# A decoder layer on 8 cores: 384 key positions for attention, low parts on the vector engine, queries in plain fp32

## The diff under test

- A core no longer owns 64 tokens in a row. It owns, of a block of 128 tokens, those of two residues modulo 4, and the host places these and the positions with the same residues in the second half of the window, the others in the first half. The first 128 places of the window are then seen by no query of attention, so keys, scores, weights and values are computed for 384 places instead of 512. The mLSTM part still uses 512.
- Convolution and the running gate rows need the tokens in order, so ScalarE writes them back in order (and a copy of the projection for the convolution, which before was read from the PSUM bank), and the results are put into placed order again.
- All low parts that GpSimd made are made on VectorE, between its other steps. The order of loads changes with them.
- The output gate projection (OM) comes ahead of the attention values (VA).
- The queries use plain fp32 with the weights stationary, so that they come out turned: no high and low parts of the first query weights or of the normalised tokens, and no turning matmuls.
- Half of the mLSTM part of the output projection moves behind the attention sums. The slots of the tiles and of the query weights in memory are rearranged.

```diff
+SEEN = slice(P, S)
+KEYS = S - P
+KC = KEYS // P
...
-XM, QA, KA, VM, VA, OM = range(6)
-SEGMENT_COLUMNS = (3, 0, 1, 4, 2, 5)
+XM, QA, KA, VM, OM, VA = range(6)
+SEGMENT_COLUMNS = (3, 0, 1, 4, 5, 2)
...
+            sp.wait_ge(xm_half, 1)
+            load_piece(KA, 0)
             sp.dma_start(cst[:], consts).then_inc(const_in, 16)
             sp.dma_start(rows_sb[:], rows).then_inc(rows_in, 16)
-            sp.dma_start(wmq[:], w_mq).then_inc(small_in, 16)
-            sp.dma_start(wmkT[:], w_mkT).then_inc(small_in, 16)
-            sp.dma_start(mhg[:], mh_g.to_broadcast([T, W])).then_inc(small_in, 16)
+            sp.wait_ge(xm_done, MH)
+            load_piece(KA, 1)
+            sp.dma_start(wmq[:], w_mq).then_inc(mq_in, 16)
+            sp.dma_start(wmkT[:], w_mkT).then_inc(mq_in, 16)
+            sp.wait_ge(q_done, 1)
+            load_piece(VM, 0)
+            load_piece(VM, 1)
             sp.dma_start(mask_sb[:], masks).then_inc(mask_in, 16)
-            for seg in range(KA, OM + 1):
-                for half in range(2):
-                    sp.wait_ge(*((xm_half, 1) if (seg, half) == (KA, 0) else segment_used[seg - 2]))
-                    load_piece(seg, half)
-                if seg == KA:
-                    sp.dma_start(xd[:], x_own).then_inc(xd_in, 16)
-                if seg == VA:
-                    sp.wait_ge(xc_ready, MH)
-                    sp.dma_start(wo_m[:], w_out[:, HALF_K:KD, :]).then_inc(wo_m_in, 16)
+            sp.dma_start(mhg[:], mh_g.to_broadcast([T, W])).then_inc(mhg_in, 16)
+            sp.dma_start(xd[:], x_own).then_inc(xd_in, 16)
+            sp.wait_ge(k_done, PAIRS)
+            load_piece(OM, 0)
+            load_piece(OM, 1)
+            sp.wait_ge(xc_ready, MH)
+            sp.dma_start(wo_m[:], w_out[:, HALF_K:KD, :]).then_inc(wo_m_in, 16)
+            sp.wait_ge(vm_done, NC_)
+            load_piece(VA, 0)
+            load_piece(VA, 1)
...
             def wide(banks, seg, blocks, signal):
                 for k in range(KD):
                     need_weights(seg, k)
                     for j in blocks:
-                        ins = three(banks[j][:], weights(seg, k, slice(j * P, (j + 1) * P)),
-                                    (x_hi[:, k, :], x_lo[:, k, :]), False, k == 0, k == KD - 1)
+                        ins = three(banks[j][:, 0:KEYS], weights(seg, k, slice(j * P, (j + 1) * P)),
+                                    (x_hi[:, k, SEEN], x_lo[:, k, SEEN]), False, k == 0, k == KD - 1)
...
-            pe.wait_ge(conv_done, 2)
+            pe.wait_ge(tap_done, 2)
             wide(pb, KA, (0, 1), k_done)
             pe.wait_ge(const_in, 16)
             pe.wait_ge(q_copied, 1)
             for p in range(PAIRS):
                 ins = mm(qb[2][:, p * T:(p + 1) * T], qrow[:, p * P:(p + 1) * P], fold, start=True, stop=True)
             ins.then_inc(qT_done, 1)
-            for j in range(2, PAIRS):
-                pe.wait_ge(conv_done, j + 1)
-                wide(pb, KA, (j,), k_done)
+            pe.wait_ge(tap_done, PAIRS)
+            wide(pb, KA, (2, 3), k_done)
...
+                tall(pb[(c + 1) % 2][:], VA, slice((c + 1) * P, (c + 2) * P), va_done,
+                     turn_outputs if c == KC - 1 else None)
...
+            pe.wait_ge(vm_copied, NC_ - 1)
+            stacked(pb[0][:], xo_hl, segment_parts(OM), o_done)
             turn_weights(3)
-            values(0)
...
-            values(1)
-            stacked(qb[1][:], xo_hl, segment_parts(OM), o_done)
-            values(2)
-            values(3)
+            for c in range(KC):
+                values(c)
...
+            pe.wait_ge(va_copied, KC)
             for p in range(PAIRS):
-                for c in range(NC_):
+                for c in range(KC):
                     ins = mm(turned_banks[p][:, 0:P], va[:, c, p * P:(p + 1) * P], pT[p][:, c, :],
-                             start=c == 0, stop=c == NC_ - 1)
+                             start=c == 0, stop=c == KC - 1)
...
+            def query(g, j, ks):
+                for k in ks:
+                    for side in range(2):
+                        first = (2 * j + side) * P
+                        ins = mm(side_banks[j][side][:, 0:T], wqs[g][:, k, first:first + P], h1T[:, k, :],
+                                 start=k == 0, stop=k == KD - 1)
+                if k == KD - 1:
+                    ins.then_inc(qry_done, 1)
...
+            def score(g, j):
+                pe.wait_ge(qryT_copied, 2 * g + j + 1)
+                if 2 * g + j >= 1:
+                    pe.wait_ge(sc_copied, 2 * g + j)
+                else:
+                    pe.wait_ge(keys_in, 16)
+                for side in range(2):
+                    ins = mm(score_bank[:, side * P:(side + 1) * P], qryT[:, j, side, :],
+                             keys[:, 4 * g + 2 * j + side, :], start=True, stop=True)
+                ins.then_inc(sc_done, 1)
             def key_scores(g, j):
                 if g and j == 0:
                     pe.wait_ge(wq_in[g], 16)
-                    pe.wait_ge(h1T_copied, 2)
-                rows_used = T if g else P
-                def turn(j):
-                    pe.wait_ge(qry_copied, 2 * g + j + 1)
-                    if 2 * g + j >= 1:
-                        pe.wait_ge(qryT_copied, 2 * g + j)
-                    for side in range(2):
-                        ins = mm(turn_bank[:, side * P:(side + 1) * P], qry[0:rows_used, j, side, :],
-                                 fold2[0:rows_used, :], start=True, stop=True)
-                    ins.then_inc(qryT_done, 1)
-                def score(j):
-                    pe.wait_ge(qryT_copied, 2 * g + j + 1)
-                    if 2 * g + j >= 1:
-                        pe.wait_ge(sc_copied, 2 * g + j)
-                    else:
-                        pe.wait_ge(keys_in, 16)
-                    for side in range(2):
-                        ins = mm(score_bank[:, side * P:(side + 1) * P], qryT[:, j, side, :],
-                                 keys[:, 4 * g + 2 * j + side, :], start=True, stop=True)
-                    ins.then_inc(sc_done, 1)
                 if g:
-                    pe.wait_ge(qry_copied, 2 * g - 1 + j)
-                cols = slice(j * 2 * P, (j + 1) * 2 * P)
-                for k in range(KD):
-                    if j == 1 and k == 3:
-                        turn(0)
-                    if j == 1 and k == 6:
-                        score(0)
-                    if g:
-                        ins = mm(qry_banks[j][0:T, 0:2 * P], h1T[:, k, :], wqs[g][:, k, cols],
-                                 start=k == 0, stop=k == KD - 1)
-                        continue
-                    pe.wait_ge(h1T_lo_ready, k // HALF_K + 1)
-                    pe.wait_ge(wq_lo_ready, k // 2 + 1)
-                    for part in (wq_hi, wq_lo):
-                        ins = mm(qry_banks[j][:, 0:2 * P], h1T_hl[:, k, :], part[:, k, cols],
-                                 start=k == 0 and part is wq_hi, stop=k == KD - 1 and part is wq_lo)
-                ins.then_inc(qry_done, 1)
-                if j == 1:
-                    turn(1)
-                    score(1)
+                    pe.wait_ge(qryT_copied, 2 * g + j - 1)
+                if j == 0:
+                    query(g, 0, range(KD))
+                else:
+                    query(g, 1, range(HALF_K - 1))
+                    score(g, 0)
+                    query(g, 1, range(HALF_K - 1, KD))
+                    score(g, 1)
...
+            turn_h1(0)
+            pe.wait_ge(wq_first_in, 16)
+            pe.wait_ge(h1T_copied, 1)
+            query(0, 0, range(2))
+            turn_h1(1)
+            query(0, 0, range(2, HALF_K))
+            pe.wait_ge(wq_in[0], 16)
+            pe.wait_ge(h1T_copied, 2)
+            query(0, 0, range(HALF_K, KD))
...
+            high_part(KA, 0)
+            high_part(KA, 1)
+            act.wait_ge(conv_in, 32)
             for h in range(MH):
                 act.wait_ge(xm_done, h + 1)
-                run(cy[:, h, :], pb[h][:], ACT.Identity, scale=conv_sb[:, h, TAPS - 1:TAPS],
-                    bias=conv_sb[:, h, TAPS:TAPS + 1]).then_inc(tap_done, 1)
+                run(in_rows(cy[:, h, :]), in_order(pb[h][:]), ACT.Identity, scale=conv_sb[:, h, TAPS - 1:TAPS],
+                    bias=conv_sb[:, h, TAPS:TAPS + 1])
+                run(in_rows(xm[:, h, :]), in_order(pb[h][:]), ACT.Copy).then_inc(tap_done, 1)
...
+            def copy_query(g, j):
                 act.wait_ge(qry_done, 2 * g + j + 1)
-                n = T if g else P
-                run(qry[0:n, j].rearrange("p s c -> p (s c)"), (pb[2], pb[3])[j][0:n, 0:2 * P],
-                    ACT.Copy).then_inc(qry_copied, 1)
-                if j == 1:
-                    copy_turned_query(g, 1)
-            def copy_turned_query(g, i):
-                act.wait_ge(qryT_done, 2 * g + i + 1)
```

(152 more changed lines are left out.)

199 lines of the change are left out of this document (87 added, 112 removed).

## The computation

```python
def _token_mixing(h, w_in, conv_w, conv_b, w_mq, w_mk, b_igate, b_fgate, mh_norm_g, w_out):
    proj = h @ w_in
    q_a, k_a, v_a, x_m, v_m, o_m, gates = jnp.split(proj, SPLIT_POINTS, axis=-1)
    # causal attention, 8 heads x 64, (window, dilation) = (128, 1), (512, 4), (2048, 16)
    attn = _dilated_attention(q_a, k_a, v_a)
    # causal conv of 4 taps, silu, q and k from it, 4 heads x 128, gated decay over all earlier tokens
    mlstm = _mlstm_mixer(x_m, v_m, o_m, gates, conv_w, conv_b, w_mq, w_mk, b_igate, b_fgate, mh_norm_g)
    return jnp.concatenate([attn, mlstm], axis=-1) @ w_out

def _peer(h, w_query, sub_keys, w_down, w_up):
    qry = (xt @ w_query).reshape(T, 8, 2, 128)
    sc = jnp.einsum('thpc,hpkc->thpk', qry, sub_keys)
    # per head: top 16 of each side, then the top 16 of the 256 sums
    # 128 experts a token, each a row of w_down and a row of w_up
    a = gelu(jnp.einsum('tkd,td->tk', w_down[ib], xb)) * softmax(best)
    return jnp.einsum('tk,tkd->td', a, w_up[ib])

h = _layer_norm(ALPHA * x + _token_mixing(x, ...), ln1_g, ln1_b)
h = _layer_norm(ALPHA * h + _peer(h, ...), ln2_g, ln2_b)
```

## The kernel as it stood

| what | before |
|---|---|
| time, median of 3 runs | 373.73 us (373.23 to 375.44) |
| time of the profiled execution | 373.79 us |
| its span on the slowest core (the other cores) | 372.0 us (366.3 to 369.6) |
| PE busy | 308.3 us, 83% |
| DVE busy | 229.2 us, 62% |
| ACT busy | 112.6 us, 30% |
| POOL busy | 133.0 us, 36% |
| DMA | 99.60 MB, mean 268 GB/s |
| of these the gathers | 67.11 MB |

### Its profile

The page is one execution under the profiler, slowest core; times in us unless marked ns, Lnnn a source line. Parts: engine busy times, 40 slices in busy tenths (PEclk is TensorE's granted clock), DMA queues, the critical chain, the costliest instruction groups (busy, mean ns, idle before and its releaser), DMA issues.

```text
span 372.0 us, 3409 instructions; the slowest of 8 cores (366.3 to 372.0 us)
## 1 busy us (share of the span) xinstructions
PE 308.3 (83%) x1119; PEld 175.6 (47%) x1119; DVE 229.2 (62%) x546; ACT 112.6 (30%) x216; POOL 133.0 (36%) x97
## 2 busy tenths in 40 slices
PE   8999999999999997885984977799886497566562
PEld 7887887887988884752321422133421122111110
DVE  2558998235144457499978159954178946555465
ACT  4657682443346753224000140004110003000001
POOL 1002866260183736170361333433243343334000
PEclk9989999999999998998796999889999989999998
DMA  8997710940894199989999999999999999999961
GB/s 209 323 307 225 236 60 18 286 150 0 250 270 159 45 290 328 288 249 321 336 337 343 342 342 343 340 346 320 330 333 343 344 339 339 348 337 344 314 250 28
DMA packets 15121, 99.60 MB, mean 268 GB/s; under 512 B 1852, under 2 KB 2108, under 8 KB 4736
## 3 DMA queue, kind: packets, MB, share of 16 engines
q0 software_dynamic: 9360, 67.11, 53.1%
q1 hardware_dynamic: 5744, 32.27, 28.8%
HBM read 99.12 MB, written 0.26 MB: 267 GB/s over the span
## 4 chain that ended last, share of the span: by engine, by line
PE 53%; DVE 19%; DMA 18%; issue 6%; ACT 2%; POOL 0%; DVEq 0%; POOLq 0%
PE proj L357 23%; DMA tile<-in_experts,eidx 18%; PE small L646 11%; DVE xd L1170 4%; PE small L411 3%; PE proj L620 3%; PE small L393 2%; PE proj L626 1%; DVE adiag L1178 1%; DVE h L1060 1%; PE small L514 1%; PE small L445 1%; PE small L606 1%; PE small L595 1%; DVE eq L1098 1%
## 5 line engine op out<-in xcount | busy, mean ns | idle before, releaser
L646 PE MATMUL small<-tile,adiag 128*64 128x512 f32 x256 | 125.3, 637 | 49.4 <-DVE adiag L1178 49.3
L1237 POOL DMA_INDIRECT tile<-in_experts,eidx x63 | 69.2, 1099 | 124.9 <-PE small L646 109.3
L1170 DVE CUSTOM_DVE_ANT_0 xd<-tile,h 128x1024 f32<-128x1024 f32 x64 | 78.4, 1225 | 35.0 <-DMA tile<-in_experts,eidx 33.7
L646 PEld LDWEIGHTS small<-tile,adiag 128*64 128x64 f32 x256 | 34.2, 145 | 138.8 <-DVE adiag L1178 82.6
L1214 POOL TENSOR_TENSOR lo<-raw,hi 128x1024 fp32r<-128x1024 f32 x16 | 40.8, 2575 | 48.3 <-ACT hi L685 48.3
L868 ACT ACTIVATE gel<-dots 128x1 f32<-128x1 f32 x64 | 12.7, 202 | 135.0 <-DVE dots L1170 134.9
L1178 DVE TENSOR_SCALAR adiag<-cst,gel,gate 128x64 f32<-128x64 f32 x64 | 22.4, 350 | 31.9 <-ACT gel L868 31.6
L357 PE MATMUL proj<-hi,x_hi 128*128 128x512 f32 x64 | 26.6, 415 | 0.0
L357 PE MATMUL proj<-x_hi,hi 128*128 128x512 f32 x64 | 26.0, 407 | 0.0
L357 PE MATMUL proj<-x_lo,hi 128*128 128x512 f32 x64 | 25.8, 403 | 0.0
L357 PE MATMUL proj<-x_hi,lo 128*128 128x512 f32 x64 | 25.8, 403 | 0.0
(11 more groups left out here) (228 smaller groups left out, 421.8 us busy)
## 6 DMA issues: line engine op xcount, KB each, us to landing
raw<-in_w_in SPq DMA_DIRECT2D x10, 1024.0 KB, 9.6
wo_m<-in_w_out SPq DMA_DIRECT2D x1, 2048.0 KB, 15.4
wo_a<-in_w_out SPq DMA_DIRECT2D x1, 2048.0 KB, 14.2
wq_first<-in_w_query SPq DMA_DIRECT2D x2, 1024.0 KB, 8.0
wq_b<-in_w_query SPq DMA_DIRECT2D x1, 2048.0 KB, 16.1
wq_c<-in_w_query SPq DMA_DIRECT2D x1, 2048.0 KB, 21.4
wq_d<-in_w_query SPq DMA_DIRECT2D x1, 2048.0 KB, 27.3
x_raw<-in_xT SPq DMA_DIRECT2D x3, 512.0 KB, 9.4
```

Source lines behind the costliest of these rows:

```text
L646: ins = mm(acc_banks[i][0:T, :], adiag[n % DIAGS][:], tile[n % SLOTS][:, 1, i * 512:(i + 1) * 512], start=False, stop=n == TILES - 1)
L1170: v.tensor_tensor_reduce(out=xd[:], in0=tile[n % SLOTS][:, 0, :], in1=h1[:], scale=1.0, scalar=0.0, op0=ALU.mult, op1=ALU.add, accum_out=d ...
L1237: nc.gpsimd.indirect_dma_start(tile[n % SLOTS][:].rearrange("p a d -> p (a d)"), None, experts, bass.IndirectOffsetOnAxis(eidx[:, n // TOP ...
```

## Timing with the edit

Change in run time: -0.62%.

With the change the kernel takes 373.44 us (median of 20 runs, 370.27 to 376.82), before it 374.81 us (20 runs, 373.11 to 377.11). The ratio is 0.9938, with a 95% interval of 0.9911 to 0.9966: a gain of 0.6%, where about 4% was forecast (the medians of all runs give 0.9963). The profiled execution took 370.27 us, its slowest core 368.5 us.

A forecast was written before the change was run, and what follows sets the result against it. TensorE was taken to bound the kernel up to the first query, and transfers from the query weights on. Savings of 18 us and some 3 us of new waits gave 373.7 - 18 + 3 = 359 us, range 352 to 367 us.

The forecast's parts named there:

- Keys and values lose a quarter: TensorE up to the first query: a quarter fewer key columns saves 5.7 us, one of four value blocks (5.49 us) falls away.
- GpSimd's subtractions slow VectorE: Layer norm and gate rows: contention with GpSimd goes, taking 2.5 us and some 8 us off the path before.
- The gate rows pay for the low parts: VectorE ahead of the gate rows: low parts of keys and mLSTM values, some 10 us, eat the 8 us won.
- TensorE waits some 3 us for low parts of the output gate: Ahead of the second weights: VectorE makes four output gate low parts, and TensorE waits some 3 us.
- the sum: Whole kernel: 18 us of savings against 3 us of added TensorE waits, 373.7 - 18 + 3 = 359 us.
- Plain queries save 3 us more: Query stage: plain matmuls replace 22 split ones (4.25 us), the turning and the splitting, saving 3 us.
- both terms together: Queries and layer norm: plain queries save 3 us, and the layer norm without GpSimd's contention 2.5 us.
- The stage of transfers keeps its length and only starts earlier: From the query weights on: transfers set the pace (DMA share 0.99), bytes stay, so same length, starting when values are done.
- The strongest opposite case: VectorE: gate rows stay slow, some 19 us of low parts unhidden, about 375 us; chance of over 1% slower 0.04.

## Afterwards

### Why the prediction was wrong

The forecast was 359 us (352 to 367), a gain of 15 us; measured were 373.44 us against 374.81 us. The way was right, the size was not.

**The main cause.** On some cores TensorE's clock falls to 1.2 GHz around the layer norm, and with the new query matmuls it does not come back while they run. These matmuls are narrow: plain fp32, weights stationary, 64 columns moving. They keep TensorE busy with hardly a gap, and still the clock stayed down for 41.0 us on three of eight cores of the profiled execution. With the clock down the first tiles are weighed later, their slots come free later, and the transfers, which set the pace there, stand idle: of the time from 146 to 340 us 11.4 to 13.7 us on these cores, 4.0 to 7.3 us on the others, and 2.1 to 3.6 us before the change. From the first gathered byte to the last of the last gather but one passed 206.2 to 208.4 us on these cores, 200.8 to 202.3 us on the others. The kernel's time is that of its slowest core, and in each of 20 runs that was one with a mean clock below 0.92 (medians 370.2 against 363.1 us).

Shown by taking it away: with two idle wide matmuls in the waits none of 24 profiled cores lost the clock at the first queries, and the kernel took 367.03 us, 0.9877 of the time before (0.985 to 0.9905). With the old order of the tiles in both, the kernel took 373.53 us without the two matmuls and 365.77 us with them. The new queries put alone into the kernel before made it slower, 378.52 to 381.20 us against 372.58 us.

What is left open is why the falls became frequent. The kernel before ran one such wide matmul between the two halves of the turned tokens, and the change dropped it; the run with the new queries alone had dropped it too, and the run with the old queries put back had it again. A kernel with the new queries and that one matmul was not run. How a fall ends does not hang on this: with the narrow queries it lasted to the tiles on 11 of 11 profiled cores (41.0 to 47.8 us), with the old ones it was over in 3.4 to 6.8 us on three of three. The format alone does not keep the clock down, as it came back during the tiles' matmuls, which are plain fp32 with 512 columns moving; the number of columns and which operand is stationary are not told apart.

The Trainium skill, page "TensorE: Matmul & The Clock Gate", section "What's actually happening", says that the slow state is the default and that activity of the engine releases it. With the old query matmuls, 256 columns wide, the runs agree (a fall at 133.7 us was over after 6.8 us); with the narrow ones they do not, if busy time counts as activity: 8.00 of 8.00 us busy, and the clock at 0.50.

Step by step:

- *Keys and values lose a quarter, 5.7 and 5.5 us.* Right. The first half of the keys went from 11.77 to 8.33 us, the second from 10.99 to 8.38 us, and one of four blocks of values (5.49 us) is gone.
- *GpSimd's subtractions slow VectorE; without them 8 us fall from the gate rows, 2.5 us from the layer norm.* Right in kind. Gate rows went from 2.75 to 0.68 us and the scans from 3.3 to 1.21 us, six rows together from 17.7 to 5.2 us, and the layer norm step from 2.07 to 0.76 us. The gate rows pay for the low parts: VectorE was busy for 229.2 us before and 230.6 us after, and did not become the bound.
- *TensorE waits some 3 us for low parts of the output gate.* Right: 2.97 to 2.98 us of idle time ahead of the second turned weights on every core. What it did not count is that on five of the eight cores the clock fell for 3.4 us there as well: the turning of the tokens begins 7.6 to 8.8 us earlier on four of these five (10.1 us on the fifth), and 9.9 to 10.9 us earlier on the three without this fall. By the sum it was 12 us.
- *Plain queries save 3 us more, with the layer norm 5.5 us.* Wrong. From the first turning of tokens to the first search for the eight largest scores a core needs 8.2 us before and 7.6 us after at full clock, 11 to 11.6 us at half. With the query part alone in the kernel before, both terms together gave 1.3 us at full clock, 4.2 us less than the forecast. The search began 8.4 us earlier (medians of eight cores, 149.9 and 141.5 us), where the sum said 15 us.
- *The stage of transfers keeps its length and only starts earlier.* Wrong, and this is the step that failed. It holds only while TensorE and VectorE free the slots in time. The stage grew by some 7 to 9 us on the cores whose clock was down. It grew by about 2 us on the others, because the change also moved half of a query group behind the eighth tile: on ScalarE the activation of the next tile stands behind it, VectorE waits (10.39 us on core 5), and the transfers idle at 210 to 214 us (share 0.27). With the old order and the two wide matmuls this gap was gone (share 0.97), and the kernel took 365.77 us, against 371.78 us before the change and 367.03 us with the wide matmuls alone, all on one chip.

The strongest opposite case, that low parts on VectorE would lie open on the path (375 us), did not happen. The danger was TensorE's clock, which the prediction took as given, although in the kernel before the clock of one core had already fallen there, for 3.4 us at 146.8 us. With both repairs, the two wide matmuls and the old order of tiles, the kernel gained 6.0 us on its chip (371.78 to 365.77 us), not 15. Of the 9 us that are missing, about 7 us are missing at the first search already (8.0 us earlier instead of 15, medians of 141.9 and 149.9 us): 4.2 us in the queries and the layer norm by the run with the query part alone, 1.1 us for the two wide matmuls, and the rest may be the clock that falls behind the wait of 2.98 us. What is missing after that agrees with the stretch of gathers on the slowest cores, still 2 to 3 us longer than before. I have not split it further.

### What to carry to other kernels

Look at the clock and the span of every core, not of one: a change that leaves half of the cores 5 us faster can leave the slowest nearly where it was. Where matmuls become narrow, check in the windows that the clock comes back behind each wait, and fill short waits ahead of them with wide matmuls that nobody reads; here two of them, which cost 1.1 us, bought 7.8 us (373.53 against 365.77 us on one chip, with the old order of tiles in both). A rewrite should not drop such fillers unnoticed, as the change did with one. And a stage that is bound by transfers keeps its length only as long as the slots are freed in time, so each step moved into it belongs on the list of costs.

### What the runs showed of the hardware

- A TensorE that is busy 8.00 of 8.00 us with fp32 matmuls of 64 moving columns can stay at 1.2 GHz: on 11 of 11 profiled cores that lost the clock at the first of them, it stayed down through all of them and into the wide matmuls of the first tiles, 41.0 to 47.8 us. The same matmuls also ran at 2.4 GHz from 134 to some 152 us when the clock had not fallen before them.
- In which of the two a core ends differed from core to core and run to run: 81 of 160 spans after the change and 34 of 48 with the old order of tiles were below a mean clock of 0.92, and none of 94 with the two wide matmuls. The wait at the first query was as long on a core that lost the clock (0.56 us) as on one that kept it (0.57 us); what decides between them is not shown.
- VectorE rows of 4x512 took 2.75 us beside GpSimd's subtractions and 0.68 us without them, scans of that shape 3.3 and 1.21 us. A low part takes GpSimd 2.575 us and VectorE 1.218 us, and leaving them to the idle GpSimd saved VectorE nothing: it was busy for 229.2 us with GpSimd making them and for 230.6 us making them itself.
